# Embedding products between two groups of sums of squares, in the output half of a hybrid decoder trunk

### What is the reference?

```python
o = o * lax.rsqrt(jnp.mean(o * o, axis=-1, keepdims=True) + EPS)   # per head: sums of squares, root, spread
o = o * norm_g.reshape(HG_HEADS, HG_DK)
y_hg = o.reshape(B, S, HG_WIDTH) * jax.nn.sigmoid(g_pre)
...
y_at = einsum('bhgqk,bkhd->bqhgd', probs, vv)
h = h + concatenate([y_hg, y_at], -1) @ w_out                        # K = 8 tiles: 4 of y_hg, 4 of y_at
h = h + conv_ffn(rmsnorm(h, g_ffn), w_up, conv_w, conv_b, w_down)
gate = sigmoid(rmsnorm(h, g_ple) @ w_ple_gate)
h = h + gate * (p @ w_ple_up)                                        # the embedding product p @ w_ple_up
return rmsnorm(h, g_final)
```

### What does the change do?

On TensorE the halo's transposes come ahead of the four turns of the probabilities. The embedding products come between the two groups of sums of squares, with waits for the banks that they write. The spread of the roots stands between the second and the third unit of the projection's attention half. On VectorE the low parts for the embedding products come ahead of the first gate scaling, and the second gate scaling goes behind the diagonals of the roots.

```diff
--- before.py
+++ after.py
@@ -979,18 +979,31 @@
             output_gate(1)
             recurrence_out()
             output_gate(2)
-            for j in range(GR):
-                turn_probs(j)
-            sum_squares(0)
-            sum_squares(1)
-
-
             pe.wait_ge(s["halo_normed"], 1)
             for g in range(KVH):
                 nc.tensor.transpose(B[3][:, 400 + 8 * g:408 + 8 * g], probs_halo[:, g, 0:P], ident[0:8, 0:8])
                 tr = nc.tensor.transpose(B[3][0:1, 416 + 8 * g:424 + 8 * g], probs_halo[:, g, P:P + 1], ident[0:8, 0:8])
             tr.then_inc(s["halo_turned"], 1)
 
+            for j in range(GR):
+                turn_probs(j)
+            sum_squares(0)
+
+            pe.wait_ge(s["probsT_act"], 1)
+            pe.wait_ge(s["probsT_dve"], 1)
+            pe.wait_ge(s["p_lo"], 1)
+            for k in range(PK):
+                n = SPLIT[("E", k)]
+                wh, wl = parts(("E", k))
+                pe.wait_ge(s["w_lo"], n + 1)
+                for half in range(2):
+                    c = halves(half)
+                    nc.tensor.matmul(B[half][:, :], pT_hi[:, k, :], wh[:, c], start=(k == 0), stop=False)
+                    nc.tensor.matmul(B[half][:, :], pT_lo[:, k, :], wh[:, c], start=False, stop=False)
+                    mm = nc.tensor.matmul(B[half][:, :], pT_hi[:, k, :], wl[:, c], start=False, stop=(k == PK - 1))
+                mm.then_inc(s["split_used"], 1)
+
+            sum_squares(1)
 
             for n in range(2):
                 if n == 0:
@@ -1014,29 +1027,16 @@
                                           start=False, stop=True)
                 mm.then_inc(s["attended"], 1)
 
-
             output_gate(HH - 1)
 
-
-            pe.wait_ge(s["p_lo"], 1)
-            for k in range(PK):
-                n = SPLIT[("E", k)]
-                wh, wl = parts(("E", k))
-                pe.wait_ge(s["w_lo"], n + 1)
-                for half in range(2):
-                    c = halves(half)
-                    nc.tensor.matmul(B[half][:, :], pT_hi[:, k, :], wh[:, c], start=(k == 0), stop=False)
-                    nc.tensor.matmul(B[half][:, :], pT_lo[:, k, :], wh[:, c], start=False, stop=False)
-                    mm = nc.tensor.matmul(B[half][:, :], pT_hi[:, k, :], wl[:, c], start=False, stop=(k == PK - 1))
-                mm.then_inc(s["split_used"], 1)
-
-
-            pe.wait_ge(s["o_diag"], 2)
-            pe.wait_ge(s["zg_ready"], 2)
-            nc.tensor.matmul(B[2][:, 0:HH * HALO], ones[0:HALO, :], o_dg_halo[:, :, :], start=True, stop=True)
-            for n in range(2):
-                nc.tensor.matmul(B[3 - n][:, 2 * P * n:2 * P * n + 2 * P], ones[:, :], o_dg[:, 2 * n:2 * n + 2, :],
-                                 start=True, stop=True).then_inc(s["o_spread"], 1)
+            def spread_o_rstd():
+
+                pe.wait_ge(s["o_diag"], 2)
+                pe.wait_ge(s["zg_ready"], 2)
+                nc.tensor.matmul(B[2][:, 0:HH * HALO], ones[0:HALO, :], o_dg_halo[:, :, :], start=True, stop=True)
+                for n in range(2):
+                    nc.tensor.matmul(B[3 - n][:, 2 * P * n:2 * P * n + 2 * P], ones[:, :], o_dg[:, 2 * n:2 * n + 2, :],
+                                     start=True, stop=True).then_inc(s["o_spread"], 1)
 
             def out_part(n, ks):
 
@@ -1046,12 +1046,20 @@
                 return mm
 
 
-            pe.wait_ge(s["y_att"], 2)
-            for n in range(4):
+            def attention_part(n):
+
                 arrived(pe, ("O", n))
                 if n == 2:
                     pe.wait_ge(s["o_out"], 2)
                 out_part(n, range(HH, KT))
+
+
+            pe.wait_ge(s["y_att"], 2)
+            attention_part(0)
+            attention_part(1)
+            spread_o_rstd()
+            attention_part(2)
+            attention_part(3)
             pe.wait_ge(s["y_hg"], 1)
             for n in range(KT):
                 if n >= 4:
@@ -1445,24 +1453,22 @@
                 dve.wait_ge(s["whole_used"], WHOLE[("G", HH - 1 if n else HH - 2)] + 1)
                 nc.vector.tensor_tensor(zg[:, c, :], src, over_heads(1 if n else 3), ALU.mult).then_inc(s["zg_ready"], 1)
 
+            dve.wait_ge(s["p_hi"], 1)
+            nc.vector.tensor_tensor(pT_lo[:, :, :], pT[:, :, :], pT_hi[:, :, :].bitcast(F32),
+                                    ALU.subtract).then_inc(s["p_lo"], 1)
+            for k in range(PK):
+                split_low(("E", k))
             gate_scaled(0)
             for j in range(1, GR, 2):
                 dve.wait_ge(s["probs_turned"], j + 1)
                 nc.vector.tensor_copy(probsT[:, 2 * j:2 * j + 2, 0:2 * P],
                                       B[SCORE_BANK[j]][:, :].rearrange("p (a c) -> p a c", a=2)).then_inc(s["probsT_dve"], 1)
-            dve.wait_ge(s["p_hi"], 1)
-            nc.vector.tensor_tensor(pT_lo[:, :, :], pT[:, :, :], pT_hi[:, :, :].bitcast(F32),
-                                    ALU.subtract).then_inc(s["p_lo"], 1)
-
             nc.vector.memset(o_col[:, 1, :], 1.0).then_inc(s["o_mean"], 1)
-            for k in range(PK):
-                split_low(("E", k))
             dve.wait_ge(s["o_summed"], 2)
             dve.wait_ge(s["o_mean"], 1)
             nc.vector.tensor_scalar(o_col[:, 0, :], B[2][:, 0:HH], 1.0 / P, EPS, ALU.mult, ALU.add)
             nc.vector.tensor_scalar(o_col[0:HALO, 1, :], B[2][0:HALO, HH:2 * HH], 1.0 / P, EPS, ALU.mult,
                                     ALU.add).then_inc(s["o_mean"], 1)
-            gate_scaled(1)
             dve.wait_ge(s["o_rstd"], 1)
             nc.vector.tensor_tensor(o_dg[:, :, :], ident[:, :].unsqueeze(1).to_broadcast([P, HH, P]),
                                     o_col[:, 0, :].unsqueeze(2).to_broadcast([P, HH, P]),
@@ -1470,6 +1476,7 @@
             nc.vector.tensor_tensor(o_dg_halo[:, :, :], ident[0:HALO, 0:HALO].unsqueeze(1).to_broadcast([HALO, HH, HALO]),
                                     o_col[0:HALO, 1, :].unsqueeze(2).to_broadcast([HALO, HH, HALO]),
                                     ALU.mult).then_inc(s["o_diag"], 1)
+            gate_scaled(1)
 
             dve.wait_ge(s["sig_g"], 2)
             dve.wait_ge(s["o_out"], 2)
```

### Where does the old version spend its time?

How to read it: one execution, slowest core, us unless ns; L and a number is a source line. 1 busy time by engine, 2 the same in 40 slices (tenths; PEclk the granted TensorE clock), 3 DMA queues, 4 the chain that set the end, 5 groups by cost and what they waited for, 6 DMA issues and landing times.

```text
span 314.1 us, 5152 instructions; the slowest of 8 cores (310.1 to 314.1 us)
## 1 busy us (share of the span) xinstructions
PE 301.8 (96%) x2027; PEld 271.3 (86%) x2027; DVE 182.2 (58%) x363; ACT 118.4 (38%) x218; POOL 67.7 (22%) x70
## 2 busy tenths in 40 slices
PE   4999999999999999999999999999999999999990
PEld 4788888988888899988998999999999999999890
DVE  0794883553581637566513218997688667864334
ACT  3975413304032132507431434553434344421143
POOL 1799930300550515230020220000000000000001
PEclk9899999999999999999959999999999999999998
DMA  7999994113000029589699999999999999800001
GB/s 168 317 288 318 293 257 133 68 46 91 0 1 2 0 51 242 184 229 296 187 270 312 342 331 342 336 263 283 312 315 311 323 306 334 272 2 0 2 0 67
DMA packets 17767, 62.00 MB, mean 197 GB/s; under 512 B 2128, under 2 KB 2768, under 8 KB 17744
## 3 DMA queue, kind: packets, MB, share of 16 engines
q1 hardware_dynamic: 17088, 60.14, 62.2%
q10 hardware_dynamic: 656, 1.54, 1.8%
HBM read 61.15 MB, written 0.52 MB: 196 GB/s over the span
## 4 chain that ended last, share of the span: by engine, by line
PE 94%; DMA 2%; ACT 1%; DVE 1%; POOLq 0%; issue 0%; DVEq 0%; POOL 0%; ACTq 0%
PE B L832 20%; PE B L1076 13%; PE B L768 5%; PE B L770 5%; PE B L769 5%; PE B L1044 5%; PE B L745 4%; PE B L744 4%; PE B L743 4%; PE B L1109 3%; PE B L1108 3%; PE B L1110 3%; PE B L733 2%; PE B L917 2%; PE B L805 2%; DMA ring<-first_in 2%
## 5 line engine op out<-in xcount | busy, mean ns | idle before, releaser
L832 PE MATMUL B<-u,ring 128*128 128x128 f32 x272 | 33.2, 275 | 0.0
L832 PEld LDWEIGHTS B<-u,ring 128*128 128x128 f32 x272 | 31.8, 192 | 0.1
L1076 PEld LDWEIGHTS B<-u,ring 128*128 128x128 f32 x256 | 30.8, 190 | 1.2
L1076 PE MATMUL B<-u,ring 128*128 128x130 f32 x256 | 31.1, 274 | 0.0
L768 PE MATMUL B<-uh,sp_hi 128*128 128x512 f32 (+1 forms) x80 | 30.3, 379 | 0.0
L770 PE MATMUL B<-uh,sp_lo 128*128 128x512 f32 (+1 forms) x80 | 29.8, 372 | 0.0
L769 PE MATMUL B<-ul,sp_hi 128*128 128x512 f32 (+1 forms) x80 | 29.8, 372 | 0.0
L519 ACT ACTIVATE sp_hi<-ring 128x1024 fp32r<-128x1024 f32 x20 | 20.9, 1054 | 18.2 <-DMA ring<-w_D_in 8.3
L502 POOL TENSOR_TENSOR stats<-stats 128x1 f32<-128x1 f32 x2 | 0.4, 192 | 122.3 <-ACT gated L686 114.8
L1189 DVE TENSOR_TENSOR sp_lo<-ring,sp_hi 128x1024 fp32r<-128x1024 f32 x20 | 26.5, 1339 | 0.0
L832 PE MATMUL B<-u_own,ring 128*128 128x130 f32 x192 | 25.4, 290 | 0.0
(11 more groups left out here) (277 smaller groups left out, 633.2 us busy)
## 6 DMA issues: line engine op xcount, KB each, us to landing
ring<-w_W_in SPq DMA_DIRECT2D x17, 512.0 KB, 8.0
ring<-w_U_in SPq DMA_DIRECT2D x16, 512.0 KB, 7.1
ring<-w_D_in SPq DMA_DIRECT2D x14, 512.0 KB, 6.7
ring<-w_O_in SPq DMA_DIRECT2D x8, 512.0 KB, 5.1
gt_raw<-w_T_in SPq DMA_DIRECT2D x8, 512.0 KB, 9.2
ring<-w_x_in SPq DMA_DIRECT2D x7, 512.0 KB, 11.8
ring_extra<-w_U_in SPq DMA_DIRECT2D x6, 512.0 KB, 7.3
ring_extra<-w_W_in SPq DMA_DIRECT2D x5, 512.0 KB, 8.6
```

What stands on the lines that cost most here:

```text
L832: mm = nc.tensor.matmul(dst, w[:, P * k:P * k + P], rhs(k), start=(k == 0), stop=(k == KT - 1))
L1076: mm = nc.tensor.matmul(B[A_BANK[i % 3]][:, 0:OH], slot(unit)[:, P * k:P * k + P], u2[:, k, :], start=(k == 0), stop=(k == KT - 1))
```

### How long did it take before?

| | before |
|---|---|
| time, median of 2 runs | 314.93 us (314.32 to 315.54) |
| the profiled execution's own time | 315.92 us |
| its span, slowest core (core 7) | 314.1 us |
| spans of the eight cores | 310.1 to 314.1 us |
| TensorE busy (PE) | 301.8 us, 96% |
| VectorE (DVE) / ScalarE (ACT) / GpSimd (POOL) busy | 182.2 / 118.4 / 67.7 us |
| TensorE's share of the chain that ended last | 94% |
| moved by DMA | 62.00 MB, 197 GB/s on the mean |

### What was predicted before the run?

TensorE was taken to bound the kernel where the change acts (94% of the span). Core 7 regains about 3.6 us; the slowest core falls to about 311.3 us, plus some 0.9 gives 312.2 us, range 310.6 to 315.0.

### Faster or slower?

Change in run time: -0.74%.

The kernel after the change takes 312.8 us (median of 11 runs), the kernel before 315.38 us (median of 10) in the same comparison. The ratio is 0.9926 with a 95% interval of 0.9906 to 0.9945. So the change makes the kernel 0.74% faster, about 2.3 us.

The account below looks back on a forecast made before the run.

Parts of the forecast that it names:

- The clock fall goes: Between output gates and output projection on TensorE: the dip to 0.50 goes on most cores; core 7 regains about 3.6 us.
- the fourth gate's share: On core 7's fourth output gate: half of its 3.83 us comes back, 1.9 us.
- What does it: Ahead of the dip on TensorE: 2.8 us of dense 512-column products between thin sums, and the 0.47 us halo wait gone.
- The halo's copy ends under the products: ScalarE's copy of the halo's probabilities, turned earlier, ends under the dense products, so TensorE's 0.47 us wait goes.
- Cores without a fall gain 0.2 to 0.5 us: Cores whose clock did not dip before the change: each gains 0.2 to 0.5 us.
- VectorE has room for the low parts: VectorE ahead of the gate scaling: its 2.88 us of idle time takes the 2.8 us of low parts.
- A wait of 0 to 0.3 us for the scaled outputs: TensorE in the output projection: scaled outputs take about 3.1 us from the last gate, against 1.9 plus 1.3 of work.
- that sum: Scaling, sigmoid, four products (1.13 us) and row scaling (0.86), about 3.1 us, against attention projection 1.9 and spread 1.3.
- The total: Whole kernel: slowest core falls to about 311.3 us, time to 312.2; chance 0.95 within 2%.
- core 7's 3.6 us: Core 7's saving: 1.9 us gate, 0.8 second attention pair, 0.5 head of the products, and the wait.
- The step from span to time: From the slowest core's span to the kernel's time: the time exceeds the span by some 0.9 us.

### Why was the prediction right, and where a step was not?

The main cause of the measured 0.74% is that TensorE's clock no longer falls to 0.50 (1.2 GHz) between the output gates and the output projection, and what keeps it up is that TensorE no longer waits 0.47 us there for ScalarE's copy of the halo's probabilities. Before the change four of eight cores fell to 0.50 within 1.4 us behind that wait and stayed there for some microseconds. TensorE's stretch from the third output gate to the end of the output projection took 29.08 us on cores without the fall and 30.63 to 32.21 us on cores with it; after the change it is 28.70 or 28.71 us on all eight. The slowest core sets the time, so the gain is that of the disturbed cores: with 28.71 us in place of each core's own number the slowest span falls from 314.1 to 311.7 us, and only 0.4 of these 2.4 us would come without the clock. What single parts of the change do was read from the stretch and not from times.

- **The clock fall goes: right.** The forecast was that it would go on most cores; it went on all. The saving on core 7 was put at 3.6 us and is 3.50 (32.21 - 28.71); the fourth gate's share of it was put at 1.9 us and is 1.8 (3.83 - 2.06).
- **What does it: the forecast gave the dense products between the thin sums and the end of the wait together; the dense products aren't needed.** With the halo's transposes moved ahead alone, and the products left behind the fourth gate, all eight cores read 28.69 or 28.70 us, as after the whole change. With the whole change but the products put back, 28.70 or 28.71. When the same kernel with the halo first was made to wait 0.53 us at that place again, by one more wait on ScalarE, three of eight cores fell to 0.50. The products between the sums by themselves, with the wait left in, also went with no fall on eight cores of one execution, but at a stretch of 29.60 us. So they look like a second way to keep the clock up, and they buy nothing once the wait is gone.
- **The halo's copy ends under the products: wrong place, right effect.** On core 2 after the change ScalarE's last halo copy starts at 155.49 us and the products at 155.88; with the products elsewhere the copy was in time as well. The four turns of the probabilities and the sums are cover enough.
- **Cores without a fall gain 0.2 to 0.5 us: right.** 29.08 - 28.71 = 0.37: the wait of 0.47, less 0.1. The halo's transposes moved ahead alone give the same 0.38, so the 0.1 is no price of breaking the sums apart; what it is was not shown.
- **VectorE has room for the low parts: right.** 2.88 us idle ahead of the gate scaling became 0.28.
- **A wait of 0 to 0.3 us for the scaled outputs: none came, and a term of that sum was mis-sized.** The attention half of the output projection was put at 1.9 us. It takes 3.7: the timeline before has 32 of its matmul records in 3.74 us, and four units are 32 records, not 16. The other side of the sum was too small as well: from the end of the last gate to the scaled outputs was put at 3.1 us and took 3.7 (164.09 to 167.79 us on core 2). TensorE has work until about 168.9 us, so some 1.1 us are to spare. So no wait came, as the low end of the forecast had it, but by two errors of which the larger helped.
- **Unpriced: what the products' move costs.** Once the products no longer stand behind the fourth gate, the spread of the roots waits for VectorE to read the gate's bank: 0.48 us, 29.22 us instead of 28.71 when the spread is put ahead of the attention half. The change hides it by placing the spread within that half. The two moves cancel; the halo's move remains.
- **The total: near, with some luck.** The slowest span was put at 311.3 us and is 311.0 in the profiled execution. The forecast does not say how it comes from core 7's 3.6 us, which alone would give 310.5; by the stretches the slowest would be core 0 with 311.7 us, and it is 311.0 because the cores came to the stretch somewhat earlier. The step from span to time was mis-sized: 0.9 us, which is about the median time less the span of one profiled execution (314.93 - 314.1). The profiled execution itself has 315.92 - 314.1 = 1.8 us, and after the change it is 312.75 - 311.0, 1.8 as well. With 1.8 the forecast would have been 313.1 us; 312.2 was stated and 312.8 measured. As a saving, 2.7 us were forecast and 2.3 measured.

The Trainium skill, "TensorE: Matmul & The Clock Gate", section "What's actually happening", says that a hardware block sets the clock by how busy the engine has been of late, and that this monitor runs free of the kernel's start. The traces fit it, though they don't show the monitor itself: the same instructions fell on four of eight cores and not on the others, and the cores reach this place at times 2.2 us apart (149.64 to 151.85 us before the change). The same page's section "HAM oscillation — how this bites in real kernels" shows the fall as the work of waits for DMA of several microseconds with no work at all. Here 0.47 us was enough, inside thin work, and the measurement decides.

What stays open: the products ahead of a wait were run in one execution, so that dense work protects against the wait is likely and not shown as firmly as the rest. The wait as the trigger is shown for cores with a granted clock of 1.00 ahead of it: 8 of 20 fell with it, none of 22 without it. It is not the whole account. In a second execution of the kernel before, four cores came to the place at 0.81 and three of them fell, one about 0.1 us ahead of the wait, behind one-column sums and tiny transposes alone. Why some cores fall and others don't was not tried further.

### What carries over to other kernels?

Look at the granted clock core by core before pricing a gap: a wait of half a microsecond between one-column sums and small attention products was worth 0.4 us by its length and some 2 us by what the clock did behind it, on the cores that set the time. When a change moves several things, find the one that takes the wait away and measure it alone; here a move of five lines gave the whole change's stretch by itself, and the larger one added nothing to it and opened a wait that a third had to hide. Take the step from span to time from one execution's own pair of numbers.

### What did the runs show of the hardware?

- The fall to 0.50 came in steps, not in a spread: 29.08 us without it, then 30.63 and 30.65, and 32.18 and 32.21. The cores lost 1.55 us or twice that.
- With a wait of about half a microsecond at that place the clock fell on about half of the cores (11 of 24) and not on the rest of the same executions. Without it, and with no dense products between, it fell on none of 24.
- In the kernel before, run again, core 4 stood at a granted clock of 0.81 and rose to 1.00 in the tiny transposes ahead of the wait, while core 5 fell from 0.81 to 0.50 in the same transposes. Core 4, in its transposes, in its wait and behind it; then core 5 in the last 0.11 us of its transposes, ahead of its wait:

```profile
176.88:177.22 0.34, 0.34 (x6) 0.23 (x4) 0.34 (x1) 0.00 (x0) 0.00 (x0) 0.85 1.45 325
177.22:177.69 0.47, 0.00 (x1) 0.03 (x1) 0.47 (x2) 0.29 (x3) 0.00 (x0) 1.00 0.75 209
178.00:180.00 2.00, 2.00 (x37) 1.64 (x32) 0.72 (x3) 0.39 (x1) 1.20 (x1) 1.00 1.03 297
...
175.72:175.83 0.11, 0.11 (x3) 0.00 (x1) 0.11 (x1) 0.00 (x0) 0.00 (x0) 0.50 1.26 484
```
